# Single-sample attention of layer one moved into the prompt's phases, output projection in one piece

**Trace summary.** How to read it: one execution, slowest core, us unless ns; L and a number is a source line. 1 busy time by engine, 2 the same in 40 slices (tenths; PEclk the granted TensorE clock), 3 DMA queues, 4 the chain that set the end, 5 groups by cost and what they waited for, 6 DMA issues and landing times.

```text
span 2853.0 us, 46079 instructions
## 1 busy us (share of the span) xinstructions
PE 2715.4 (95%) x17590; PEld 2650.6 (93%) x17590; DVE 1772.6 (62%) x2806; ACT 988.8 (35%) x1872; POOL 739.8 (26%) x363
## 2 busy tenths in 40 slices
PE   7999999899888999999999979898999999999998
PEld 6999999788688999999999969798999999999998
DVE  6777831666515666666666777894266666666665
ACT  5666631776104122111122145683131111111222
POOL 2121122453202222222222243363222222222221
PEclk9999999888758999999999989898999999999999
DMA  3222243542434433333333402443634433334342
GB/s 115 90 74 81 82 139 97 161 159 72 149 96 96 92 85 85 85 88 89 85 85 85 85 18 75 163 156 108 138 75 92 89 88 88 87 85 85 85 85 71
DMA packets 227026, 275.67 MB, mean 97 GB/s; under 512 B 29562, under 2 KB 199938, under 8 KB 224834
## 3 DMA queue, kind: packets, MB, share of 16 engines
q1 hardware_dynamic: 226914, 274.17, 37.5%
HBM read 237.90 MB, written 125.62 MB: 127 GB/s over the span
## 4 chain that ended last, share of the span: by engine, by line
PE 82%; DVE 8%; issue 5%; ACT 3%; DMA 1%; POOL 1%; SPq 0%; DVEq 0%; ACTq 0%; POOLq 0%
PE acc L369 22%; PE acc L371 22%; PE acc L370 22%; PE aux L1943 2%; PE aux L2374 2%; PE acc L2603 1%; PE acc L1911 1%; PE acc L1868 1%; PE aux L852 1%; PE aux L851 1%; PE acc L1902 1%; PE acc L2361 1%; DVE arena L1395 1%; PE acc L2344 1%; DVE f_lo L1416 1%
## 5 line engine op out<-in xcount | busy, mean ns | idle before, releaser
L369 PE MATMUL acc<-xh,w_hi 128*128 128x344 f32 x3504 | 1137.9, 325 | 27.9 <-DVE xl L414 7.6
L371 PE MATMUL acc<-xh,w_lo 128*128 128x344 f32 x3504 | 1129.3, 322 | 0.0
L370 PE MATMUL acc<-xl,w_hi 128*128 128x344 f32 x3504 | 1129.3, 322 | 0.0
L344 POOL TENSOR_TENSOR w_lo<-w_raw,w_hi 128x1024 fp32r<-128x1024 f32 x194 | 500.4, 2585 | 1821.9 <-ACT w_hi L334 1821.9
L369 PEld LDWEIGHTS acc<-xh,w_hi 128*128 128x128 f32 x3504 | 667.2, 190 | 36.6 <-issue 17.7
L371 PEld LDWEIGHTS acc<-xh,w_lo 128*128 128x128 f32 x3504 | 667.4, 190 | 0.0
L370 PEld LDWEIGHTS acc<-xl,w_hi 128*128 128x128 f32 x3504 | 667.0, 190 | 0.2
L1081 DVE TENSOR_TENSOR hT<-hT,acc 128x1032 f32<-128x1032 f32 x184 | 226.0, 1229 | 386.1 <-PE acc L371 386.1
L334 ACT CAST w_hi<-w_raw 128x1024 fp32r<-128x1024 f32 x194 | 201.7, 1050 | 561.8 <-PE acc L371 516.9
L369 PE MATMUL acc<-f_hi,w_hi 128*128 128x344 f32 x1056 | 341.2, 323 | 19.9 <-DVE f_lo L1416 15.5
L371 PE MATMUL acc<-f_hi,w_lo 128*128 128x344 f32 x1056 | 338.6, 321 | 0.0
(11 more groups left out here) (330 smaller groups left out, 3212.5 us busy)
## 6 DMA issues: line engine op xcount, KB each, us to landing
out_a_w_sample<-in_cache_a_kv_w SPq DMA_DIRECT2D x23, 2848.0 KB
w_raw<-in_ffn_w_up SPq DMA_DIRECT2D x88, 512.0 KB, 3.8
scratch<-arena SPq DMA_DIRECT2D x46, 516.0 KB, 3.1
w_raw<-in_ffn_w_down SPq DMA_DIRECT2D x44, 512.0 KB, 3.5
w_raw<-in_a_w_in SPq DMA_DIRECT2D x36, 512.0 KB, 4.3
out_a_w_sample<-in_cache_a_kv_w SPq DMA_DIRECT2D x8, 2044.0 KB
arena<-in_cache_a_kv_w SPq DMA_DIRECT2D x24, 512.0 KB, 3.8
w_raw<-scratch SPq DMA_DIRECT2D x17, 512.0 KB, 5.1
```

Of the source, the lines that this page charges most:

```text
L344: pool.tensor_tensor(w_lo[:, slot, :], w_raw[:, slot, :], w_hi[:, slot, :].bitcast(F32), ALU.subtract).then_inc(lo_ready, 1)
L369: pe.matmul(out, whi, ahi, start=first, stop=False)
L370: pe.matmul(out, whi, alo, start=False, stop=False)
L371: return pe.matmul(out, wlo, ahi, start=False, stop=last)
```

**Timings so far.**

| quantity | before |
|---|---|
| time, median of 3 runs | 2829.84 us (2829.18 to 2831.34) |
| the profiled execution's own time | 2854.82 us |
| its span | 2853.0 us |
| mean granted TensorE clock | 0.955 |
| PE busy | 2715.4 us (95%) |
| DVE busy | 1772.6 us (62%) |
| ACT busy | 988.8 us (35%) |

**Computes.**

```
A_GROUPS = ((128, 1), (512, 4), (2048, 16))
def dilated_attention_sample(q, k_new, v_new, kv_cache, window, dil):
    kc = concat([kv_cache[:, 0], k_new]);  vc = concat([kv_cache[:, 1], v_new])
    idx = wb + arange(T)[:, None] - arange(window // dil + 1)[None, :] * dil
    s = einsum('nthd,ntmhd->nthm', q, kc[:, idx]) * hd ** -0.5
    p, lse = softmax_lse(s)
    o = einsum('nthm,ntmhd->nthd', p, vc[:, idx])
...
wts = softmax(stack(lses, axis=0), axis=0)
h = h + (sum over groups of outs * wts) @ w_out      # 512 -> 1024
h = h + conv_ffn(rms_norm(h), ...)
```

**Patch.**

- The samples' scores and softmax move into the value phase. The query rows are written to a small DRAM tensor and read back, broadcast over 128 partitions by DMA, so that TensorE no longer spreads them. VectorE does two of the twelve steps after each of the chunks 27 to 32.
- The products of the cached values become jobs of the attention's pipeline: one group of 12 products with 2 columns each for each of the 8 samples, every third step. The new values' rows are turned at three steps, and one job sums up.
- The output projection takes all three thirds of a chunk at once, with its weights loaded once. Of the first two chunks, three of four blocks are multiplied before the last pair of heads is ready.
- Buffers move to make room: some rows that were staged in raw weights are staged in split weights.

```diff
-U_FFN0 = U_AOUT + 8
+U_FFN0 = U_AOUT + 4
...
+        def sample_jobs_at(k):
+            if 5 <= k < 5 + NG:
+                return [("vr", k - 5)]
+            n, r = divmod(k - 8, 3)
+            if 0 <= n < NS and r == 0:
+                return [("pv", n)]
+            return [("pn",)] if k == SUMS_AT else []
...
+        def sample_job_pe(pe, name):
+            wait_bank_a(pe, name)
...
+            elif name[0] == "pv":
+                n = name[1]
+                pe.wait_ge(ZA.step, 10)
+                for g in range(NG):
+                    pe.wait_ge(ZA.cache[g], 16 * (STEPS_A // 2 + n + 1))
+                for c in range(4):
+                    for g in range(NG):
+                        mm = pe.matmul(bank[:, 2 * c:2 * c + 2],
+                                       s_vals[g][:, P * c:P * c + P],
+                                       s_pT[:, 64 * g + 8 * c + n:64 * g + 8 * c + n + 33:32],
+                                       start=g == 0, stop=g == NG - 1)
...
+        def sample_keys_sp(sp, n0):
...
+            else:
+                sp.wait_ge(ZA.summed, n0)
+            for n in (n0, n0 + 1):
+                g, s2 = divmod(n, NS // 2)
+                sp.dma_start(s_key[n % 2], cache_rows(g, s2, 0)).then_inc(ZA.cache[n % 2], 16)
+                sp.dma_start(s_mul[n % 2], sample_q[g, 2 * s2:2 * s2 + 2, :].unsqueeze(0).to_broadcast([P, 2, CROW])) \
+                    .then_inc(ZA.cache[2 + n % 2], 16)
...
+        def sample_step_dve(v, n):
             g, s2 = divmod(n, NS // 2)
+            to = s_stc.rearrange("p (g h c s) -> p g s c h", g=NG, h=2, s=NS)
+            v.wait_ge(ZA.cache[n % 2], 16 * (n // 2 + 1))
+            v.wait_ge(ZA.cache[2 + n % 2], 16 * (n // 2 + 1))
+            v.tensor_tensor(s_mul[n % 2], s_mul[n % 2], s_key[n % 2], ALU.mult).then_inc(ZA.multiplied, 1)
+            v.wait_ge(ZA.multiplied, n + 1)
             for e in range(2):
+                ins = v.tensor_reduce(to[:, g, 2 * s2 + e], s_mul[n % 2][:, e].rearrange("p (c h d) -> p c h d", h=2, d=HD),
+                                      AX_X, ALU.add)
+            ins.then_inc(ZA.summed, 1)
...
-        def spread_pe(pe, n):
...
-            for e in range(2):
-                for x in (s_qh, s_ql):
-                    mm = pe.matmul(acc[:, (2 * n + e) % 4, :], s_sel[:, 2 * s2 + e, :],
-                                   x[:, CROW * g:CROW * g + CROW], start=x is s_qh, stop=x is s_ql)
-            mm.then_inc(ZA.spread, 1)
...
-        def aout_first_pe(pe, n):
...
-            out_main(pe, n // 2, acc[:, 4 + n % 2:5 + n % 2, 0:TH], U_AOUT + n // 4, n // 2 % 2, 4, (n % 2,),
-                     w_used if n % 4 == 3 else first_full)
...
+        AHEAD_K = 3
+
+        def aout_part_pe(pe, n, j0, j1):
...
+            for t in range(NT):
+                for j in range(j0, j1):
+                    mm = product(pe, acc_set(n)[:, t, :], w1[:, j, cols], w2[:, j, cols], third(xh[:, j, :], t),
+                                 third(xl[:, j, :], t), j == 0, j == 3)
+            return mm
...
         def aout_pe(pe):
             pe.wait_ge(ZA.fin, 1)
+            pe.wait_ge(DA.masked, masked_to(A_UNITS - 1))
+            pe.wait_ge(DA.o_lo, 2 * AHEAD_K)
+            aout_part_pe(pe, 0, 0, AHEAD_K)
+            for half in range(2):
+                wait_emptied(pe, ("w", A_PAIRS - 1, NG - 1, half))
+            aout_part_pe(pe, 1, 0, AHEAD_K)
+            pe.wait_ge(DA.o_lo, 2 * A_PAIRS)
             for n in range(KC):
                 if n >= 2:
                     pe.wait_ge(h_added, n - 1)
-                out_main(pe, n, acc_set(n)[:, 2:3, :], U_AOUT + 4 + n // 2, n % 2, 4, (2,),
-                         w_used if n % 2 else res_full)
+                aout_part_pe(pe, n, AHEAD_K if n < 2 else 0, 4).then_inc(w_used if n % 2 else res_full, 1)
```

More of the change, by code:

```diff
@@ L305, in __init__ @@
                     return
-                self.spread = sem(f"{p}_spread")
+                self.rows = sem(f"{p}_rows")
                 self.multiplied = sem(f"{p}_multiplied")
                 self.summed = sem(f"{p}_summed")
-                self.kept = sem(f"{p}_kept")
         ZA, ZB = Sample("sa", 4), Sample("sb", 2)
@@ L594, in conv_tables_pe @@
                 pe.wait_ge(rot_used, 3 * Q_B)
+                pe.wait_ge(ZA.kt, 2 * NG)
             if n >= 2:
@@ L715, in conv_tables_dve @@
             l, part = divmod(n, 3)
+            if n == 1:
+                v.wait_ge(ZA.rows, 16 * NG)
+                v.wait_ge(ZA.out, 16 * NG)
             v.wait_ge(tab_turned, n + 1)
@@ L926, in proj_a @@
                     step(lambda: main(n, 0, 0, t), lambda: aux_of(n - 1, 0, 0, t) if n <= 24 else None)
-                if CONV_AT <= n < CONV_AT + 6 and not aux_first:
+                    if not aux_first and n in (25, 26):
+                        sample_rows_pe(eng, NT * (n - 25) + t)
+                    if not aux_first and (n, t) == (A_CHUNKS - 1, 1):
+                        sample_probs_pe(eng)
+                if aux_first:
+                    continue
+                if CONV_AT <= n < CONV_AT + 6:
                     conv_tables_pe(eng, n - CONV_AT)
+                if n == 33:
+                    sample_scores_pe(eng)
         def proj_a_pe(pe):
@@ L936, in main @@
             def main(n, m, i, t):
-                if t == 0:
+                if t == 0 and (m or n + 2 < A_CHUNKS):
                     split_ahead(act, U_QKV + n, m, i)
@@ L940, in main @@
                 proj_evac(act, CH + n + m * i, n % 2, U_QKV + n, m, i, t, gain)
+                if m == 0 and 0 <= NT * (n - 25) + t - 1 < 2 * NG:
+                    sample_rows_act(act, NT * (n - 25) + t - 1)
+                if m == 0 and (n, t) == (34, 1):
+                    sample_exp_act(act)
                 if m == 0 and n == FIRST_SPLIT and t == 0:
@@ L967, in proj_a_dve @@
                     consts_dve(v)
+                if n == 25:
+                    sample_news_dve(v)
                 if CONV_AT <= n < CONV_AT + 6:
                     conv_tables_dve(v, n - CONV_AT)
+                    for m in range(2 * (n - CONV_AT), 2 * (n - CONV_AT) + 2):
+                        sample_step_dve(v, m)
+                if n == 33:
+                    sample_max_dve(v)
+                if n == 34:
+                    sample_share_dve(v)
+            sample_probs_dve(v)
         def store_chunk(sp, c, k, to):
@@ L1108, in aout_pe @@
                     pe.wait_ge(h_added, n - 1)
-                out_main(pe, n, acc_set(n)[:, 2:3, :], U_AOUT + 4 + n // 2, n % 2, 4, (2,),
-                         w_used if n % 2 else res_full)
+                aout_part_pe(pe, n, AHEAD_K if n < 2 else 0, 4).then_inc(w_used if n % 2 else res_full, 1)
         def aout_act(act):
[L1113 to L1121, removed]
+            for x in range(2):
+                act.wait_ge(DA.v_out[x], 16 * 13 * A_PAIRS // 2)
+            for i in range(4):
+                if i == 0:
+                    wait_job(act, ("v", A_GRP - 1, 1))
+                split_ahead(act, U_AOUT + i)
+                if i:
+                    for k in (2 * i - 2, 2 * i - 1):
+                        square_act(act, 1, k, lambda e: e.wait_ge(h_added, k + 1))
+            split_hi_act(act, 1, 0)
+            split_hi_act(act, 1, 1)
             split_hi_act(act, 1, 2)
@@ L1133, in aout_dve @@
                 else:
-                    v.wait_ge(w_used, U_AOUT + 4 + n // 2 + 1)
-                h = third(hT[:, n, :], 2)
-                v.tensor_tensor(h, h, acc_set(n)[:, 2, :], ALU.add).then_inc(h_added, 1)
+                    v.wait_ge(w_used, U_AOUT + n // 2 + 1)
+                add_to_h(v, n, n % 2)
                 if n:
@@ L1573, in build @@
         STEPS_A = NG * NS // 2
-        s_r0, s_r1, s_r2, s_r3, s_r4, s_r5, s_all, s_pT, s_dg, s_D, s_stc, s_red, s_of, s_kvn = carve(
-            *[1024] * 6, 387, 192, 192, 192, 192, 8, 32, 24 * P)
-        s_prod = arena[:, ARENA - 96:ARENA]
[L1579 to L1584, removed]
+        s_k0, s_q0, s_k1, s_q1 = [arena[:, a0:a0 + 1024].rearrange("p (a n) -> p a n", a=2)
+                                  for a0 in (T, T + 1032, 5 * T, 5 * T + 1032)]
+        s_key, s_mul = [s_k0, s_k1], [s_q0, s_q1]
+        s_all = arena[:, T:T + 387]
+        s_stc, s_red, s_dg = [arena[:, a0:a0 + n] for a0, n in ((10296, 192), (10488, 8), (10496, 192))]
+        s_prod = arena[:, ARENA - 96:ARENA]
+        s_sum = arena[:, ARENA - 96:ARENA - 32].rearrange("p (s c h) -> p s c h", c=4, h=2)
+        s_of = arena[:, ARENA - 32:ARENA]
+        s_vals = [w_raw[:, 0, 0:CROW], w_raw[:, 0, CROW:2 * CROW], w_raw[:, 2, 0:CROW]]
+        s_tail = u_tail[:, 3:10, :].rearrange("p a c -> p (a c)")
+        s_cols = s_tail[:, 0:24 * NS].rearrange("p (c s) -> p c s", s=NS)
+        s_vcols = s_tail[:, 24 * NS:36 * NS].rearrange("p (c s) -> p c s", s=NS)
+        s_pT = s_tail[:, 0:192]
+        s_state = st_T[:].rearrange("p l s c -> p (l s c)")
```

(159 more changed lines are left out.)

212 lines of the change are left out of this document (49 added, 163 removed).

**Outcome.** Faster: a run takes 0.78% less time than it did.

The changed kernel takes 2808.01 us (median of 4 runs, 2807.68 to 2809.85); the kernel before takes 2830.59 us in the same comparison (4 runs, 2829.18 to 2831.86). The ratio is 0.9922, 95% interval [0.9905, 0.9939]: 22.6 us faster, where 70 us were forecast, and outside the forecast range of 2736 to 2785 us.

A forecast was written before the change was run, and what follows sets the result against it. TensorE was taken to wait for single-sample work and run it at half clock between the first attention's last value product and the first FFN product. 91 + 3 - 7 - 17 = 70 us gain: 2760 us, between 2736 and 2785.

The forecast's parts named there:

- What is left of the projection: From first output-projection product to FFN: 288 products at 44.5 us, plus 3 us clock, 9 us norm and splitting, minus 4: about 53 us.
- The gain in that stretch: First output-projection product to first FFN product: 144.3 us before, about 53 us after, so 91 us leave.
- The attention, 17 us net: In the attention, TensorE busy 47.91 of 50 us: eight groups of 12 narrow products, row turns and sums cost 17 us net.
- The value phase, 7 us: VectorE has room for twelve steps, but TensorE is full: 28 extra transposes and waits for 1 MB per step cost about 7 us.
- The 3 us ahead of the projection: Two sample steps of about 2.4 us each leave VectorE's chain before the first output-projection product: 3 us more gain.
- The strongest rival: Narrow products pull the attention's clock from 0.93 towards 0.50, stretching 250 to some 350 us; about 2855 us; slower: 0.04.

**Why the prediction was right in its direction and wrong in its size.**

The forecast was 2760 us, a gain of 70 us: 91 us less between the first output-projection product and the FFN, 3 us less ahead of it, 7 us more in the value phase and 17 us more in the attention. Measured were 2808.01 us, a gain of 22.6 us. **The main cause of the small gain: the samples' work was not hidden where it was put. It went into phases in which TensorE already set the pace, and brought the first product of the output projection 45 to 52 us later. Nearly half of that are the narrow products of the cached values: with one product in place of the twelve per sample the kernel took 2785.09 us, 22.9 us less than the 2808.01 us of the changed kernel.** The second cause is that the 91 us were taken from an execution that was slower than usual in just that stretch.

The kernel before was profiled twice (2854.82 and 2822.55 us for the profiled executions; its timed median is 2830.59 us). Changes in us by stretch, with the changed kernel's profile of 2808.22 us (the scores are the first step of the attention, whose tail runs on to the projection):

| stretch | forecast | against the first profile of before | against its second profile |
|---|---|---|---|
| up to the first score product (the value phase) | +7 | +13.1 | +14.4 |
| first to last score product (the attention) | +17 | +44.2 | +47.9 |
| last score to first output-projection product | -3 | -12.1 | -10.2 |
| from there to the first FFN product | -91 | -92.3 | -67.3 |

- **What is left of the projection: right in its sum, and that was luck.** Forecast were 53 us up to the FFN; 51.9 us were measured. The products were put at 43.5 us (288 at the pace of the value phase, 3 us for a rising clock, 4 us off) and took 49.7 us at a granted clock of 0.94; norm and splitting were put at 9 us, and TensorE waited 2.27 us for them, since most of it ran beside the products. PE's timeline shows the last product of the projection and the first of the FFN (start, us, what, idle before and what ended it):

```profile
847.55 0.32 PE L372 MATMUL acc<-xh,w_lo 128*128 128x344 f32 x1
850.14 0.42 PE L370 MATMUL acc<-xh,w_hi 128*128 128x344 f32 x1 [2.27 <-DVE xl L414]
```

- **The gain in that stretch: the size was read from an execution that was not typical.** The 144.3 us were measured once, in a profile 24 us longer than the timed median. In a second profile of the same kernel, of 2822.55 us, the stretch takes 119.2 us, since the part with the cached values runs at a granted clock of 0.87 and not 0.50 (41.8 us and not 68.6 us). That part is not the cached values alone, as the prediction read it: about 29 of the 68.6 us were pieces of the output projection between them. So only 67 us could leave there against that execution, and between 67 and 92 us against a typical one. The warning was in the page before: the profiled execution's own time beside the median.
- **The attention, 17 us net: mis-sized, the largest miss.** From the first to the last score product the attention grew by 44 to 48 us. Against the second profile TensorE's busy time in that stretch grew by 45.8 us (178.07 to 223.85 us) and its idle time by 2.2 us. The narrow products take 23.7 us of it, and the new values' row turns (1.8 us) and the sums (2.4 and 1.6 us) 5.8 us, so that by subtraction some 16 us fall to the products that were there before, at a granted clock of 0.82 and not 0.92. The prediction assumed at most 0.2 us for a product, 19 us for all; they took 23.7 us, more than the whole term. That 0.2 us came near is luck: it was read from sixteen instructions in 3.21 us at half clock, but these are eight products of two instructions each, 0.40 us per product there and 0.22 us at full clock. The loss of clock was left out of the sum. With one product in place of the twelve the clock of the stretch was 0.87, the stretch was 26.8 us shorter, and 21.1 us of growth remained. One part of the rest was seen in the time: with only the first cached values loaded later, behind the prompt's rows, the kernel took 2803.31 us beside 2808.49 us, though the wait that this removed was followed by another. The rest was not taken apart further.
- **The value phase, 7 us: half of what it cost.** VectorE did have room (18.36 of 40 us busy from 460 to 500 us, TensorE still full), as forecast. A wait that the forecast did not have stands at its start: TensorE stands 6.71 us until the sample columns have landed, and the granted clock from 380 to 400 us is 0.83, where the kernel before had 1.00 (columns: length, busy us with instructions of PE, PEld, DVE, ACT, POOL; PEclk, DMA share, GB/s; the changed kernel, then the kernel before):

```profile
380.00:400.00 20.00, 15.34 (x94) 14.65 (x95) 3.42 (x5) 5.40 (x9) 4.73 (x2) 0.83 0.73 175
```

```profile
380.00:400.00 20.00, 20.00 (x129) 20.00 (x128) 5.78 (x6) 5.42 (x9) 7.01 (x3) 1.00 0.89 264
```

  With the sample rows turned two thirds of a chunk later (and the first cached values loaded later) that wait was gone, but the key loads started later as well, TensorE waited 5.0 us at the samples' scores, and the first score product came at 513.9 us, where it had been at 513.8 us; the kernel took 2805.47 us. So this wait is not what the phase's 13 to 14 us can be put down to, and what sets them stays open.
- **The 3 us ahead of the projection: more came, for other reasons.** The projection follows the last score product sooner (after 41.3 us and not 51.5 to 53.4 us). In the second profile of before 4.6 us pass between the last weighting and the projection's first product (741.53 to 746.09 us); in the changed kernel, which multiplies its first chunks before the last pair of heads is ready, none. Part was given back: TensorE waits 12.82 us ahead of the last weighting, where it waited 5.4 us in the second profile of before, and the chain that ends there now holds a weight split of 3.4 us by ScalarE and GpSimd, as the changed kernel's chain shows (start, us, what):

```profile
783.22 1.04 ACT w_hi L335
...
784.33 2.34 POOL w_lo L345
786.67 0.95 POOL arena L2182
...
787.67 10.60 PE acc L1966 x48
```

- **The strongest rival, narrow products that pull the attention's clock to 0.50: it went part of the way.** The clock fell to 0.80 from 600 to 650 us, where the kernel before had 0.93, and with the narrow products nearly all gone it was 0.90. It cost some microseconds beyond the products' own time (26.8 us of stretch for 21.1 us of products), not the 100 us of that case.

A product with 2 columns is not cheap: each is two pairs of a weight load and a matmul, and 24 such pairs in 2.58 us are 108 ns each at full clock, where a product of 344 columns in the value phase (one pair) took 154 ns (40.00 us for 259). The chain of the changed kernel shows one sample's twelve products (start, us, what):

```profile
585.28 2.58 PE acc L2028 x24
```

The Trainium skill, page "TensorE: Matmul & The Clock Gate", section "LDWEIGHTS (loading the stationary operand)", puts a weight load at its columns divided by 1.2, which is 107 ns for 128 columns. The spacing of the pairs agrees with it at full clock (105 to 108 ns); at half clock it was 201 ns (16 in 3.21 us). That the weight load sets this spacing was not tested by a run of its own.

In short: 67 to 92 us left, 45 to 52 us came back ahead of it. For a typical execution of the kernel before (2830.59 us), 8 us above its second profile, that is an estimated 75 us against 52 us, if those 8 us lie in that stretch, as 25 of the 32 us between the two profiles did; 23 us are left, near the measured 22.6 us. Of the 47 us that the forecast was off, this estimate puts some 24 us on the attention with its tail, 16 us on the stretch read from the slower execution, and 7 us on the value phase.

**What to carry to other kernels.**

Work that leaves a stretch where an engine waits is a gain only as far as it lands where that engine has idle time; price it in the new place as fully exposed if the same engine sets the pace there, by the measured time of one such product and not by its columns when the products are narrow, and name what it may do to the granted clock as a term of its own. Compare the profiled execution's own time with the timed median before any duration is taken from its trace, and take a second profile when they differ by as much as the effect that is to be forecast.

**What the runs showed of the hardware that was not expected.**

The same 289 instructions of the same kernel (192 of products with 2 columns, the rest almost all of products with 344) ran at a granted clock of 0.50 from end to end in one execution (68.64 us); in another they began at half clock and rose to full clock in the second group of narrow products (41.80 us at 0.87 on the mean). TensorE was busy without a gap in both. This stretch holds most of what sets the two profiled executions apart (25 of 32 us). Whether it is also why the kernel before scattered over 29 us in 14 runs, and the changed one over 6 us in 9, is not shown: only two executions were profiled.
